# First norm from x as loaded, scaled in chunks; bias rows between the first units; column sums folded; h copied out ahead of y's sum

### What does this kernel compute?

```
xn = rmsnorm(x) * g_mix_pre
x1 = x + rmsnorm(W_o(sum_b sigmoid(g_b(xn)) * P_b(mixer_b(xn)))) * g_mix_post
h  = [u, v] = W_up(rmsnorm(x1) * g_ffn_pre)          # 2 x 5632 channels
a  = gelu(conv3(u)) * conv3(v)                       # causal, 3 taps, per channel
y  = x1 + rmsnorm(W_down(a)) * g_ffn_post
rmsnorm(x) = x * rsqrt(mean(x*x) + 1e-6)
```

### What does the change do?

Opening: squares are taken from `x_nat` with tokens on partitions, summed along the free axis by ACT's accumulator; the rstd is made for three columns and spread by a diagonal matrix and one matmul. Transposes use four banks; DVE copies three chunks of four. Scaling goes in pieces of 1, 1, 2, 4, 4 and 4 chunks. Bias rows stand behind units 1, 2 and 3 on PE, and behind the fourth split on ACT; prow's transposes stand behind unit 0.

```diff
+FIRST = ((0, 1), (1, 1), (2, 2), (4, 4), (8, 4), (12, 4))
 ACT:
+        e.activation(col[0:1, 15:16], ones[0:1, 0:1], ACT.Sqrt).then_inc(act.sem, act.step("first_root"))
+        e.activation(sq_s[:, :], x_nat[0:NS, 2, :], ACT.Square, accum_out=col[0:NS, 8:9])\
+        for q in range(4):
+            e.wait_ge(x_landed[q], 16)
+            for m in range(2):
+                e.activation(sq_n[:, m, q, :], x_nat[:, m, 512 * q:512 * q + 512], ACT.Square,
+                             accum_out=col[:, 4 * m + q:4 * m + q + 1]).then_inc(act.sem, act.step(("x_sq", m)))
+            c = 4 * q + 3
             e.wait_ge(pe.sem, pe.at(("xT", c)))
+            e.activation(x_T[:, c, :], ps[:, 3, 0:TOK], ACT.Copy).then_inc(act.sem, act.step(("x_T", c)))
+        e.activation(col[:, 12:15], col[:, 9:12], ACT.Sqrt).then_inc(act.sem, act.step("x_sd"))
         e.dma_start(x_dram.ap(), x_T[:, :, :]).then_inc(landed["x_saved"], 16)
-        for q in range(4):
-            squares("mix_pre", x_T, sq_a, q, [])
         hi(unit_no(0, 8, 0, 0))
-        root("mix_pre")
+        for c, n in FIRST[0:3]:
+            norm_hi(c, n)
         hi(unit_no(0, 8, 0, 1))
+        for c, n in FIRST[3:5]:
+            norm_hi(c, n)
-        bias_rows(0, 2)
-        norm_hi("mix_pre", xw, 0)
-        bias_rows(2, 3)
-        for q in range(1, 4):
-            norm_hi("mix_pre", xw, q)
-        bias_rows(3, 6)
         hi(unit_no(0, 8, 0, 2))
+        norm_hi(*FIRST[5])
+        hi(unit_no(0, 8, 0, 3))
+        bias_rows(0, 3)
+        bias_rows(3, 6)
         bias_rows(6, 9)
-        hi(unit_no(0, 8, 0, 3))
         bias_rows(9, N_HEADS)
 DVE:
+        e.tensor_reduce(col[:, 12:14], view(col, P, 0, [[4, 2], [1, 4]]), AX.X, ALU.add)
+        (two tensor_scalar for the variance; wait for ACT's root; reciprocal; diagonal; gains)
+        e.wait_ge(pe.sem, pe.at("x_rstd"))
+        scaled(0, 1)
+        scaled(1, 1)
+        lo(unit_no(0, 8, 0, 0))
+        norm_lo(0, 1)
+        norm_lo(1, 1)
+        scaled(2, 2)
+        norm_lo(2, 2)
+        scaled(4, 4)
+        lo(unit_no(0, 8, 0, 1))
+        norm_lo(4, 4)
         (tabx)
+        scaled(8, 4)
+        norm_lo(8, 4)
         (wait for prowT; conv)
+        scaled(12, 4)
+        lo(unit_no(0, 8, 0, 2))
+        norm_lo(12, 4)
+        lo(unit_no(0, 8, 0, 3))
 PE:
-        for q in range(4):
-            sums("mix_pre", sq_a, q, 7)
+        e.matmul(ps[:, 7, 0:TOK], ones[:, :], stat[:, 1, :], start=True, stop=True)\
+            .then_inc(pe.sem, pe.step("x_rstd"))
-        bias_rows(0, 3)
         for j in range(4):
-            unit(unit_no(0, 8, 0, j), xn_hi, xn_lo, 4 * j, 0, j == 0, j == 3)
-            bias_rows(3 * j + 3, min(3 * j + 6, N_HEADS))
+            unit(unit_no(0, 8, 0, j), xn_hi, xn_lo, 4 * j, 0, j == 0, j == 3, fresh="mix_pre")
+            if j == 0:
+                (prow's four transposes)
+            else:
+                bias_rows(3 * j - 3, 3 * j if j < 3 else N_HEADS)
```

```diff
+        def fold(tag, sq, what, ready):
+            for s, v in ready:
+                e.wait_ge(s, v)
+            e.tensor_tensor(sq[:, 0:2, :], sq[:, 0:2, :], sq[:, 2:4, :], ALU.add).then_inc(dve.sem, dve.step((tag, "fold", what)))
         def col_sums(tag, bank, at, sq, first):
-            for c in range(4):
+            for c in range(2):
```

```diff
+        lo(ffn_unit(0, 1))
         col_variance("mix_post", 3, 0)
@@ low_chunks(1, 4)
-        lo(ffn_unit(0, 1))
@@ ffn_round, ACT
                 hi(ffn_unit(i, j))
+                if j == 4 and not down:
+                    for q in range(4):
+                        x1_squares(q)
@@ ffn_round, DVE
                 lo(ffn_unit(i, j))
+                if j == 4 and not down:
+                    (the three add_squares of ffn_pre)
+                    fold_sum("ffn_pre", sq_x[1], 3)
@@
             if down:
                 lo(ffn_unit(i, 8))
                 lo(ffn_unit(i, 9))
+            h_out(i, 1, u0 + 8)
+            if down:
                 y_add(i, 0, ffn_unit(i, 8))
                 lo(ffn_unit(i, 10))
-            h_out(i, 1, u0 + 8)
             conv_pair(i, 1, 0)
@@ ffn_round, PE
-                    if fixed and i == 0 and s == 1 and j == 0:
+                    if fixed and i == 0 and s == 1 and j == 1:
                         (column sums of ffn_pre)
-                    if fixed and i == 0 and s == 1 and j == 1:
+                    if fixed and i == 0 and s == 1 and j == 2:
                         (rstd of ffn_pre)
```

More of the change, by code:

```diff
@@ L1108, in scaled @@
[L1108 to L1134, removed]
-            e.wait_ge(pe.sem, pe.at(("xT", c)))
-            e.tensor_copy(x_T[:, c, :], ps[:, 4, 0:TOK]).then_inc(dve.sem, dve.step(("x_T", c)))
+        def scaled(c, n):
+            for k in range(c, c + n):
+                e.scalar_tensor_tensor(out=xw[:, k, :], in0=x_T[:, k, :], scalar=gains[:, k:k + 1],
+                                       in1=ps[:, 7, 0:TOK], op0=ALU.mult, op1=ALU.mult)\
+                    .then_inc(dve.sem, dve.step(("mix_pre", "w", k)))
@@ new lines, in norm_lo @@
+        def norm_lo(c, n):
+            e.wait_ge(act.sem, act.at(("mix_pre", "hi", c)))
+            e.tensor_tensor(xn_lo[:, c:c + n, :], xw[:, c:c + n, :], xn_hi[:, c:c + n, :].bitcast(F32), ALU.subtract)\
+                .then_inc(dve.sem, dve.step(("mix_pre", "lo", c)))
+        for c in range(KC):
+            if c % 4 == 3:
+                continue
+            e.wait_ge(pe.sem, pe.at(("xT", c)))
+            e.tensor_copy(x_T[:, c, :], ps[:, c % 4, 0:TOK]).then_inc(dve.sem, dve.step(("x_T", c)))
@@ L1491, in _ @@
         low_chunks(12, 16)
-        add_squares("ffn_pre", sq_x[0][:, :, :], sq_x[1][:, :, :], 1, (0, 1))
-        for q in (2, 3):
-            e.wait_ge(dve.sem, dve.at(("ffn_pre", "sum", q - 1)))
-            add_squares("ffn_pre", sq_x[0][:, :, :], sq_x[1][:, :, :], q, (q,))
         def h_out(i, s, done):
@@ L1570, in ffn_round @@
                 lo(ffn_unit(i, j))
+                if j == 4 and not down:
+                    add_squares("ffn_pre", sq_x[0][:, :, :], sq_x[1][:, :, :], 1, (0, 1))
+                    for q in (2, 3):
+                        e.wait_ge(dve.sem, dve.at(("ffn_pre", "sum", q - 1)))
+                        add_squares("ffn_pre", sq_x[0][:, :, :], sq_x[1][:, :, :], q, (q,))
+                    fold_sum("ffn_pre", sq_x[1], 3)
             if not down:
@@ L1639, in turn @@
             return e.transpose(dst, src, ident[0:n, 0:n])
-        def sums(tag, sq, q, bank):
-            e.wait_ge(act.sem, act.at((tag, "sq", q)))
-            for k in range(4):
-                mm = e.matmul(ps[:, bank, 0:TOK], ones[:, :], sq[:, q, k, :], start=q == 0 and k == 0,
-                              stop=q == 3 and k == 3)
-            mm.then_inc(pe.sem, pe.step((tag, "ss", q)))
         def col_sums(tag, bank, at, sq, first):
-            for c in range(4):
+            for c in range(2):
                 for m, t0 in enumerate((0, P, TOK - P)):
@@ L1654, in col_sums, with unit @@
             return mm
-        def unit(no, x_hi, x_lo, k0, side, first, last, k=SEG, n=4, fresh=False):
+        def unit(no, x_hi, x_lo, k0, side, first, last, k=SEG, n=4, fresh=None):
             u, _, _, s = no
@@ L1660, in unit @@
             for r in range(k):
-                if fresh:
-                    e.wait_ge(dve.sem, dve.at(("ffn_pre", "lo", k0 + r)))
+                if fresh == "ffn_pre" or fresh and any(a == k0 + r for a, _ in FIRST):
+                    e.wait_ge(dve.sem, dve.at((fresh, "lo", k0 + r)))
                 for c in range(n):
@@ L1710, in _ @@
         for j in range(4):
-            e.wait_ge(dve.sem, dve.at(("mix_pre", "lo", j)))
-            unit(unit_no(0, 8, 0, j), xn_hi, xn_lo, 4 * j, 0, j == 0, j == 3)
-            bias_rows(3 * j + 3, min(3 * j + 6, N_HEADS))
+            unit(unit_no(0, 8, 0, j), xn_hi, xn_lo, 4 * j, 0, j == 0, j == 3, fresh="mix_pre")
+            if j == 0:
+                e.wait_ge(landed["prow"], 32)
+                for r in range(4):
+                    mm = turn(ps[:, 5, 88 * r:88 * r + 88], prow[:, r, :], 88)
+                mm.then_inc(pe.sem, pe.step("prowT"))
+                e.wait_ge(landed["oh_prompt"], 16)
+            else:
+                if j == 1:
+                    e.wait_ge(dve.sem, dve.at("tabx"))
+                    e.wait_ge(dve.sem, dve.at("conv"))
+                bias_rows(3 * j - 3, 3 * j if j < 3 else N_HEADS)
         e.wait_ge(act.sem, act.at(("urow", N_HEADS - 1)))
@@ L2063, in _ @@
         mm.then_inc(pe.sem, pe.step("histc"))
-        e.wait_ge(dve.sem, dve.at(("mix_post", "sum", 2)))
+        e.wait_ge(dve.sem, dve.at(("mix_post", "fold", 2)))
         col_sums("mix_post", 3, 0, sq_b[:, 2], True)
-        e.wait_ge(act.sem, act.at(("mix_post", "sq", 3)))
+        e.wait_ge(dve.sem, dve.at(("mix_post", "fold", 3)))
         col_sums("mix_post", 3, 0, sq_b[:, 3], False).then_inc(pe.sem, pe.step(("mix_post", "ss")))
```

89 lines of the change are left out of this document (44 added, 45 removed).

### What does the profiler show before the change?

The page is one execution under the profiler, slowest core; times in us unless marked ns, Lnnn a source line. Parts: engine busy times, 40 slices in busy tenths (PEclk is TensorE's granted clock), DMA queues, the critical chain, the costliest instruction groups (busy, mean ns, idle before and its releaser), DMA issues.

```text
span 2168.8 us, 37749 instructions
## 1 busy us (share of the span) xinstructions
PE 2025.3 (93%) x15937; PEld 1946.6 (90%) x15937; DVE 1088.6 (50%) x1115; ACT 734.9 (34%) x619; POOL 76.1 (4%) x182
## 2 busy tenths in 40 slices
PE   7999986899999999999999898898998988988987
PEld 5999985699999999999999898898998988988986
DVE  4333325444434444437734575556556555555655
ACT  4333332343334443343343332232322322322322
POOL 0000002000000000000000110000000000000000
PEclk9999997899999999999998899999999999999997
DMA  6545522567676676747663344545645645655532
GB/s 232 169 158 173 181 72 73 179 208 259 217 223 219 229 230 222 251 149 277 235 215 117 117 156 138 173 165 180 225 165 177 219 164 181 215 175 197 188 126 59
DMA packets 187432, 396.15 MB, mean 183 GB/s; under 512 B 10745, under 2 KB 19985, under 8 KB 185786
## 3 DMA queue, kind: packets, MB, share of 16 engines
q1 hardware_dynamic: 182236, 359.38, 50.1%
q10 hardware_dynamic: 4567, 32.23, 3.7%
q0 software_dynamic: 528, 3.08, 0.4%
HBM read 374.87 MB, written 47.09 MB: 195 GB/s over the span
## 4 chain that ended last, share of the span: by engine, by line
PE 89%; DVE 5%; ACT 3%; issue 2%; DMA 0%; ACTq 0%; DVEq 0%; SPq 0%
PE ps L1666 26%; PE ps L1668 26%; PE ps L1667 26%; PE ps L1639 3%; ACT w_hi L726 1%; DVE w_lo L1095 1%; PE ps L1922 1%; PE ps L1652 1%; PE ps L1879 1%; PE ps L1885 1%; DVE H L1505 1%; PE ps L1645 1%; PE ps L1817 0%; PE ps L1910 0%; DMA x_nat<-in_x_prompt 0%
## 5 line engine op out<-in xcount | busy, mean ns | idle before, releaser
L1666 PE MATMUL ps<-xn_hi,w_hi 128*128 128x288 f32 x3104 | 925.5, 298 | 18.4 <-DVE w_lo L1095 6.2
L1668 PE MATMUL ps<-xn_hi,w_lo 128*128 128x288 f32 x3104 | 920.2, 296 | 0.0
L1667 PE MATMUL ps<-xn_lo,w_hi 128*128 128x288 f32 x3104 | 918.9, 296 | 0.0
L726 ACT ACTIVATE w_hi<-w_raw 128x2048 fp32r<-128x2048 f32 (+1 forms) x272 | 514.1, 1890 | 1111.9 <-PE ps L1668 1099.0
L1095 DVE TENSOR_TENSOR w_lo<-w_raw,w_hi 128x2048 fp32r<-128x2048 f32 (+1 forms) x272 | 614.4, 2259 | 548.3 <-ACT w_hi L726 548.2
L1666 PEld LDWEIGHTS ps<-xn_hi,w_hi 128*128 128x128 f32 x3104 | 587.4, 189 | 28.7 <-issue 11.3
L1667 PEld LDWEIGHTS ps<-xn_lo,w_hi 128*128 128x128 f32 x3104 | 587.2, 189 | 0.0
L1668 PEld LDWEIGHTS ps<-xn_hi,w_lo 128*128 128x128 f32 x3104 | 587.2, 189 | 0.0
L1666 PE MATMUL ps<-act_hi,w_hi 128*128 128x288 f32 x704 | 219.3, 312 | 60.2 <-DVE H L1507 57.4
L1667 PE MATMUL ps<-act_lo,w_hi 128*128 128x288 f32 x704 | 217.3, 309 | 0.0
L1668 PE MATMUL ps<-act_hi,w_lo 128*128 128x288 f32 x704 | 217.3, 309 | 0.0
(11 more groups left out here) (284 smaller groups left out, 1506.9 us busy)
## 6 DMA issues: line engine op xcount, KB each, us to landing
w_raw<-in_w_in SPq DMA_DIRECT2D x104, 1024.0 KB, 6.6
w_raw<-in_w_up SPq DMA_DIRECT2D x88, 1024.0 KB, 5.1
w_raw<-in_w_down SPq DMA_DIRECT2D x44, 1024.0 KB, 5.1
k_half<-in_cache_k SPq DMA_DIRECT2D x64, 256.0 KB, 3.4
v_half<-in_cache_v SPq DMA_DIRECT2D x64, 256.0 KB, 3.3
w_raw<-in_w_o SPq DMA_DIRECT2D x16, 1024.0 KB, 5.2
out<-in_cache_win ACTq DMA_DIRECT2D x32, 512.0 KB, 4.4
w<-in_cache_win SPq DMA_DIRECT2D x40, 256.0 KB, 4.2
```

What stands on the lines that cost most here:

```text
L726: e.activation(w_hi[s][:, 0:k, 0:n], w_raw[slot][:, 0:k, 0:n], ACT.Copy).then_inc(hi_ready, 1)
L1666: e.matmul(dst, w_hi[s][:, r, cols], x_hi[:, k0 + r, :], start=first and r == 0, stop=False)
L1667: e.matmul(dst, w_hi[s][:, r, cols], x_lo[:, k0 + r, :], start=False, stop=False)
L1668: mm = e.matmul(dst, w_lo[s][:, r, cols], x_hi[:, k0 + r, :], start=False, stop=last and r == k - 1)
```

### How fast was the old version?

| | us |
|---|---|
| median of 3 runs | 2170.81 (2168.53 to 2171.68) |
| the profiled execution | 2170.57 |
| its span in the profile | 2168.80 |
| PE busy | 2025.3 (93%) |
| DVE busy | 1088.6 (50%) |
| ACT busy | 734.9 (34%) |
| POOL busy | 76.1 (4%) |
| mean granted TensorE clock | 0.957 of full |

### Did it help?

Change in run time: -4.5%.

The changed kernel takes **2073.81 us** (median of 4 runs, 2067.82 to 2074.67) against 2170.98 us for the kernel before in the same comparison (4 runs, 2168.53 to 2171.68): a ratio of 0.9548, 95% interval 0.9529 to 0.9568. Five further runs gave 2073.15 us and a ratio of 0.9560 (0.9544 to 0.9576). The forecast was 2073.3 us. The profiled execution took 2074.67 us, its span is 2072.9 against 2168.8: 95.9 us less.

The account below looks back on a forecast made before the run. PE, busy 93% of the span, was taken as the bound. Rounds 81.1, seam 9.0, tail 4.0 and opening 3.3 make 97.4 us; 2170.6 less that is 2073.2, stated as 2073.3 us, range 2064 to 2084.

Parts of the forecast that it names:

- opening: Start of the kernel through unit 4: unit 0 14.7 us earlier, net 3.3 us less, bounds -1 and 7.
- seam: Between `w_o` and FFN: earlier variance, no wait at unit 4, one new wait; net 9.0 us less, bounds 6 and 11.
- rounds: FFN rounds: `h_out(i,1)` ahead of y's sum removes unit 9's wait and the low clock behind it; 81.1 us less.
- tail: Column sums at the end: two folds on DVE and 12 matmuls instead of twenty-four; 4.0 us less, 3.3 to 4.6.
- the cost of the wait from period to period: FFN rounds: wait and low clock together, read between units 8: 84.39 us a round, 8.07 over 76.32.
- R1: Rival, FFN rounds: the wait shrinks but stays, one to two us per round; 2085 to 2098 us, chance 0.08.
- R4: Rival, FFN rounds: weight loads become the bound and the kernel gets slower; 2188 us at 7.3 us a load, chance 0.02.
- the new wait: Seam, before the ninth FFN unit: `h_out(0,0)` needs the late rstd, so PE waits 2.9 us.
- just in time: Seam: squares, sums and fold until 1221.9, then `lo` of unit 5 until 1224.2, when unit 4 ends.
- the bound of 11 us: Seam: upper bound of the gain, when the clock stays up between units 2 and 3.
- The stall of 0.6 us before unit 2: Opening: PE stalls 0.6 us before unit 2, as DVE has `tabx`, `conv`, scaling and both splits.
- 12 matmuls: 2136.1 to about 2139.7: Tail: halved column sums run from 2136.1 to about 2139.7, against 2143.9 before; 4.0 us less.

Follow-up runs that it names:

- Experiment 1: Kernel before with only `h_out(i,1)` moved ahead of `y_add(i,0)` and `lo` of unit 10: 2088.36 us against 2170.03, ratio 0.9624.
- experiment 3: Changed kernel with `h_out(i,1)` put between `y_add(i,0)` and `lo` of unit 10: 2111.48 us, ratio 0.9734 to the kernel before.
- experiment 6: Changed kernel with x1's squares and sums put back ahead of the split of unit 4 in the seam: 2080.71 us, one run.
- experiment 4: Changed kernel with bias rows four behind unit 1, six behind unit 2, none behind unit 3: 2059.56, 2066.68, 2073.04 us; a fourth run 6504.87, unexplained.
- experiment 7: Changed kernel with the tail's last sum of squares and first fold ahead of the last `y_add` on DVE: 2067.26 us, one run.
- experiment 8: Changed kernel with bias rows behind units 1 and 2, seam splits moved earlier, tail's squares and fold ahead of the last `y_add`: 2066.56 us, ratio 0.9526.

### Why was the prediction right, by its own steps?

The two profiled executions can be compared: the clock fell at two of the three points of the `W_o` stage in both. The anchors on DVE, of the kernel before and then of the changed one, are the sum of squares behind `W_o` and the last variance:

```profile
1165.45 1.35 DVE L1427 TENSOR_TENSOR sq_b<-sq_b 128x1152 f32<-128x1152 f32 x1
2143.96 0.16 DVE L1431 TENSOR_SCALAR col<-ps 128x3 f32<-128x3 f32 x1 [8.64 <-PE ps L1652]
...
1162.69 1.35 DVE L1437 TENSOR_TENSOR sq_b<-sq_b 128x1152 f32<-128x1152 f32 x1
2047.62 0.16 DVE L1449 TENSOR_SCALAR col<-ps 128x3 f32<-128x3 f32 x1 [4.54 <-PE ps L1668]
```

| part | forecast | measured | read from |
|---|---|---|---|
| opening | 3.3 | 2.76 | sum behind `W_o`: 1165.45 to 1162.69 |
| seam | 9.0 | 9.76 | unit 8 of round 1: 1315.58 to 1303.06, less the 2.76 |
| rounds | 81.1 | 81.18 | nine periods, 759.49 - 686.81, and 14.86 - 6.36 |
| tail | 4.0 | 2.20 | variance 2143.96 to 2047.62, less the above, and 0.44 lost behind it |
| sum | 97.4 | 95.9 | spans 2168.8 and 2072.9 |

**Rounds: right, and for the reason given.** The step that carried it was to take the cost of the wait from period to period and not from the row of waits (57.4 us): the row leaves out the clock behind it. Experiment 1 shows the size alone, experiment 3 that the position in DVE's list sets it. R1 (0.65 us of margin isn't enough) fell; the measured margin is 0.72 to 0.79 us. R4 (weight loads bound the rounds) fell too: in stretches of 200 us from 1340 us on DMA moves 201 to 212 GB/s, and PE is busy for 200.00 us of each.

**Seam: right, with one wait misplaced.** The variance comes 2.4 us earlier (forecast 2.2), unit 4 has no wait, `H` follows the rstd at 1236.57, which with the opening's 2.76 is 1239.3 on the old axis, as forecast; the new wait is 3.13 us (2.9). Unit 5 was to be "just in time" and waits 1.41 us. Its split is no later than forecast; PE is earlier: the clock stayed up behind the stop before unit 3, so unit 3 ended at 1213.4 (1216.2 on the old axis) instead of 1217.8, and what that gave went into this wait. So a gain upstream of a bound split was worth nothing, and the bound of 11 us for a clock that stays up was too high. The clock stayed up behind the new wait too (PE alone in the 3 us behind it: busy, granted clock, DMA share, GB/s):

```profile
1245.00:1248.00 3.00, 2.52 (x19) 1.00 0.50 106
```

The 0.8 us over the forecast come later in round 1: nine units take 57.58 us from 1245.48, and took 58.45 from 1257.13, where 57.24 would be undisturbed; a few tenths of waiting behind late splits are gone. That the place of the squares and sums sets unit 4's wait is shown by experiment 6: the wait is back, 5.92 us long.

**Opening: right.** Unit 0 starts at 26.57 (forecast 26.7), unit 4 at 68.87 (69.1), its wait is 6.25 us (6.6). The stall of 0.6 us before unit 2, a small term of the sum, didn't come: PE is busy for 10.00 us from 40 to 50. At the end of unit 4 the 14.9 us of unit 0 are 3.4 (80.94 to 77.53), and behind `W_o` 2.8. They shrank first because 10 rows instead of 7 stand between the units, then by the new wait, then by the lower clock in unit 4, which takes 77.53 - 68.87 = 8.66 us instead of 6.36. ACT's strict order makes the wait, as experiment 4 shows by moving the rows: it goes.

**Tail: the one mis-sized term.** The step "12 matmuls: 2136.1 to about 2139.7" gives them 3.6 us, as if the clock fell at the same place in their list as before. The old 8.45 us held some 2.1 us of records at the upper clock and then records at the lower. In the profiled execution PE stands 2.18 us instead of 1.39 ahead of them, the clock falls at the first records, and they take 5.02 us. But that is one draw: behind the same wait the same 24 records took between 2.81 and 5.25 us in the eight executions listed under experiment 7, 4.2 on average. The forecast gave one figure where the runs show a range, and the 3.3 to 4.6 us that it allowed were too narrow. Another 0.44 us is lost behind the variance, where the transposes at the end took 7.82 instead of 7.05 us; they took 6.91 to 7.82 us in kernels with the same tail.

**How much is luck.** That the mechanisms hold is not: the rounds alone are 81 of 97 us, in experiments of their own. That the sum comes within a microsecond or two is in part luck, as the clock decides over 3.1 us in the `W_o` stage and over 2.4 us in the tail from one execution to the next.

### What carries over to other kernels?

An instruction that frees a PSUM bank belongs at the first place in its engine's list where its input is ready; what is put ahead of it is paid beyond the margin (0.79 us here), plus, often, the clock behind the wait. When work is moved off the path, look at what else its engine's list now holds ahead of the next split: here four bias rows behind unit 3 took back 8.3 of the 14.9 us that unit 0 had won (experiment 4). Where the clock falls inside a group of matmuls, its duration doesn't scale with their count: ask at which clock the removed instructions ran before halving the time. Measure a gain of a few microseconds between two anchors of one trace, and look first whether the clock fell at the same places in both traces: experiment 7's 2.9 us were 0.3 against an execution in which it had not.

### What did the runs show of the hardware?

The same idle stretch has more than one price. Behind 2.85 us of idleness the granted clock fell to 0.50 in six rounds of ten and stayed at 1.00 in four, nearly in alternation. Behind 1.96 us at the three points of the `W_o` stage it fell at two of them in nine profiled executions and at none in three. Behind 3.13 us before the ninth FFN unit it stayed up in six executions of eight and fell in experiments 4 and 6. Behind 2.18 us in the tail it stayed up through the column sums in two executions of eight. A fall costs 1.5 us in a unit (10.99 against 9.47, 13.26 against 11.73) and up to 2.4 us in the tail (5.25 against 2.81). In the opening of experiment 8 it fell once among bias rows with no recorded idle time before it (0.56 from 56 to 60 us).

The Trainium skill, "TensorE: Matmul & The Clock Gate", Part 1, says that the gate's counter runs freely and that the number of slow matmuls therefore varies from run to run; the trace agrees, with 2.81 to 5.25 us for the same 24 records behind the same wait. The Trainium skill's same page, section "Why this matters for your kernels", advises against idle gaps of PE above a length that it gives. The gaps of 1.96 and 2.85 us here are shorter than that and cost the clock as well, so the measured rows decide: an idle stretch of 2 to 3 us is to be priced at itself and, by chance, 1.5 to 2.4 us more.
